# Attention by pairs of heads: one reciprocal and one evacuation for two heads, and three engines' orders by pair

## The chip, the cores and the metric

The kernel runs on one NeuronCore of a Trainium2 chip, in float32 throughout. Five engines work side by side and meet only through semaphores: TensorE (PE, with its weight loads as PEld), VectorE (DVE), ScalarE (ACT), GpSimd (POOL) and SyncE (SP), which issues most DMAs. The metric is the device time of one execution in microseconds.

## The reference, cut to what matters

A trunk of two layers over 256 tokens of width 1024: attention, a two-level mixture of 16 experts, and a gated per-layer embedding. Only the attention is touched. Eight heads attend to their own keys under a dilated mask, and eight others attend twice, over selected blocks and over a window; all come to a softmax over at most 256 keys:

```python
s = jnp.einsum('bgrqd,bgkd->bgrqk', qb, kw).astype(jnp.float32) * scale - m * wdist.astype(jnp.float32)
p = jax.nn.softmax(jnp.where(wok, s, NEG), axis=-1)
o_w = jnp.einsum('bgrqk,bgkd->bgrqd', p.astype(vw.dtype), vw)
...
return g[..., 0:1] * o_cmp + g[..., 1:2] * unblock(o_s) + g[..., 2:3] * unblock(o_w)
```

So a layer has 24 "heads" `HEADS[j]`: j = 0 to 7 of kind "a" (no gate), then 16 of kinds "s" and "w" (gated, so that the scaling multiplies twice). Two neighbouring heads 2n and 2n+1 are pair n; there are 12 pairs.

## The kernel before, in words

Every engine runs a program written out by hand, in order. In the attention loop a head passes through seven steps, on three engines:

- TensorE, `scores(n)` (lines 643 and 645): the score matmuls of both heads of pair n, into PSUM banks 4 to 7 (`4 + j % 4`).
- VectorE, `add_cost(j)` (line 1335): adds the distance costs to the scores of a head and takes the row minimum, two instructions with a read of the accumulator behind each; it raises `costed`.
- ScalarE, `weights(j)` (line 1034): the exponential, two instructions with their sums into `den`; it raises `expd`.
- VectorE, `scale_weights(j)`: a reciprocal of the sums (line 1343) and two multiplications (line 1349); it raises `scaled`.
- TensorE, `turn_weights(j)` (line 660): three transposes into PSUM bank `2 + j % 2`; it raises `turnedP`.
- ScalarE, `evac_weights(j)` (line 1041): copies the transposed weights to SBUF (`prT`); it raises `prT_ready`.
- TensorE, `weigh(n)` (lines 683 to 689): weights times values for both heads of pair n; it raises `summed`.

The orders before: TensorE goes by pair, `turn_weights(2n)`, `scores(n + 2)`, `weigh(n - 1)`, `turn_weights(2n + 1)`. VectorE goes by head: at step j `add_cost(j)`, then `scale_weights(j - 1)`. ScalarE goes by head too: at step j `evac_weights(j - 4)` (`LAG = 4`), then `weights(j)`. Before the loop TensorE has issued `scores(0)`, `scores(1)` and the last value projection (line 505). In the last turn of the loop, parts of the output product (`out_product`, line 707) stand between the transposes; after the loop the rest of it follows, then the normalisation, the router and the experts. SyncE loads the expert weights; at the piece `ATT_PIECES + FIRST_LATE` it waits until the attention is over (line 434), since the buffers behind it overlay the attention's work space.

Of the kernel before, what the change touches and what calls it, by code (L numbers as in the profile page):

```python
# [11 lines left out]
ACT = mybir.ActivationFunctionType  # L12
AX = mybir.AxisListType

P = 128
# [140 lines left out]
class Chain:  # L156
# [17 lines left out]
    cmp_out=1, va_out=1, blk_ready=4, kb_act=4, vs_ready=1, vw_ready=1, gate_act=1, gate_dve=1, qb_dve=1, qb_act=1,  # L174
    gelu_x=1, gelu_t=2, gelu_done=1, qk_act=2, qk_dve=2, kc_ready=2, vc_ready=8, va_act=1, va_dve=1, cscore=1,
    cexp_in=1, cexp=1, cprob=1, cturn=1, cturned=1, score=24, costed=48, expd=48, scaled=24, turnedP=24,
    prT_ready=24, summed=12, oT_dve=2, oT_act=2, wo_out=2, cost_made=16, blk_zero=1, hid_turned=1,
    hidT_ready=1, x_added=4, logitsT=1, bias_out=1, bias_ready=1, logitsT_ready=1, routed=1, rank_in=1, ranked=1, counted=1, gexp_in=1, gexp=1,
    eexp_in=1, eexp=1, route_done=1, picked=PAIRS, pickw_ready=PAIRS - STORED, gathered=2 * PAIRS, xg_ready=2 * PAIRS,
    th_ready=PAIRS, act_ready=PAIRS, act_turned=PAIRS, actT_ready=PAIRS, pick_turned=PAIRS - STORED,  # L180
# [6 lines left out]
def build_trunk(nc, x_in, small_in, parts_in, table_in, fgain_in, w_in, w_out, w_ck1, w_cv1,  # L187
# [3 lines left out]
    with ctx:  # L191
# [21 lines left out]
        ps = ctx.enter_context(nc.psum_tensor("ps", [P, 8, 512], F32))  # L213
# [140 lines left out]
        def cum(l, name, n):  # L354

            return PER_LAYER[name] * l + n
# [35 lines left out]
                   + [(br, i) for i in range(HB // 2) for br in ("s", "w")])  # L392
        HEADS = [(kind, 2 * i + q) for kind, i in PAIRS_H for q in range(2)]
        NHD = len(HEADS)
        LAG = 4

        def pair_tile(n):
            kind, i = PAIRS_H[n]
# [3 lines left out]
        WHOLE = [2, 4, 8, 12]  # L402
# [52 lines left out]
        def pe_layer(pe, l):  # L455
# [195 lines left out]
            def turn_weights(j):  # L651
                pe.wait_ge(s["scaled"], cum(l, "scaled", j + 1))
                if j == 0:
                    pe.wait_ge(s["cexp_in"], cum(l, "cexp_in", 1))
                if j == 1:
                    pe.wait_ge(s["vc_ready"], cum(l, "vc_ready", 8))
                if j >= 2:
                    pe.wait_ge(s["prT_ready"], cum(l, "prT_ready", j - 1))
                for c in range(0, 3 * P, P):
                    m = nc.tensor.transpose(ps[:, 2 + j % 2, c:c + P], pr[:, j % BUF_W, c:c + P], ident)  # L660
                m.then_inc(s["turnedP"], 1)

            def weigh(n):

                kind, i = PAIRS_H[n]
                pe.wait_ge(s["prT_ready"], cum(l, "prT_ready", 2 * n + 2))
                if n == 0:
                    pe.wait_ge(s["va_act"], cum(l, "va_act", 1))
                    pe.wait_ge(s["va_dve"], cum(l, "va_dve", 1))
                tile = pair_tile(n)  # L670
                if n == 2:
                    pe.wait_ge(s["cturned"], cum(l, "cturned", 1))
                if kind == "s" and i == 0:
                    pe.wait_ge(s["oT_dve"], cum(l, "oT_dve", 1))
                if kind == "s" and i == 2:
                    pe.wait_ge(s["oT_act"], cum(l, "oT_act", 1))
                b = (tile // 2) % 2
                c = (tile % 2) * SEQ
                out = [ps[q * HD:(q + 1) * HD, b, c:c + SEQ] for q in range(2)]
                if kind == "s":  # L680
                    for q in range(2):
                        h = 2 * i + q
                        mm(out[q], vbd[:, h // REP, (h % REP) * HD:(h % REP + 1) * HD],
                           pcT[:, h // REP, :], start=True, stop=False)
                for q in range(2):
                    mm(out[q], head_v(2 * n + q, 0), prT[:, (2 * n + q) % 4, 0:SEQ],  # L686
                       start=(kind == "a"), stop=False)
                for q in range(2):
                    m = mm(out[q][:, P:SEQ], head_v(2 * n + q, 1), prT[:, (2 * n + q) % 4, SEQ:3 * P],
                           start=False, stop=(kind != "s"))  # L690
                m.then_inc(s["summed"], 1)

            def turn_compressed():

                pe.wait_ge(s["cprob"], cum(l, "cprob", 1))
                for g in range(KVB):
                    for t in range(TT):
                        at = g * SEQ + t * P
                        m = nc.tensor.transpose(ps[:, 1, at:at + P],
                                                pc[:, t, g * REP:(g + 1) * REP, :]  # L700
                                                .rearrange("p h c -> p (h c)"), ident)
                m.then_inc(s["cturn"], 1)

            def out_product(t, half, k0=0, k1=KT):

                for k in range(k0, k1):
                    m = mm(ps[:, 4 + 2 * t + half, :], hT[:, k, t * P:(t + 1) * P], slot8(P_WO0 + half)[:, k, :],  # L707
                           start=(k == 0), stop=(k == KT - 1))
                return m

            LAST = NHD // 2 - 1
            for n in range(NHD // 2):
                turn_weights(2 * n)
                if n + 2 < NHD // 2:
                    scores(n + 2)
                if n >= 1:
                    weigh(n - 1)
                if n == 1:
                    turn_compressed()
                if n == LAST:  # L720
                    arrived(P_WO0)
                    pe.wait_ge(s["costed"], cum(l, "costed", 2 * (NHD - BUF_S + 1)))
                    pe.wait_ge(s["oT_act"], cum(l, "oT_act", 1))
                    pe.wait_ge(s["oT_dve"], cum(l, "oT_dve", 2))
                    out_product(0, 0, 0, 2)
                turn_weights(2 * n + 1)
            out_product(0, 0, 2, 3)
            weigh(LAST)
            out_product(0, 0, 3, 6)

# [227 lines left out]
        def act_layer(act, l):  # L958
# [68 lines left out]
            def weights(j):  # L1027

                for t in range(TT):
                    act.wait_ge(s["costed"], cum(l, "costed", 2 * j + t + 1))  # L1030
                    if j >= BUF_W and t == 0:
                        act.wait_ge(s["turnedP"], cum(l, "turnedP", j - BUF_W + 1))
                    c, n = (0, P) if t == 0 else (P, SEQ)
                    A(pr[:, j % BUF_W, c:c + n], cost[:, j % BUF_S, c:c + n], ACT.Exp, scale=-1.0,  # L1034
                      bias=low[:, j, t:t + 1], accum_out=den[:, j, t:t + 1]).then_inc(s["expd"], 1)

            def evac_weights(j):
                act.wait_ge(s["turnedP"], cum(l, "turnedP", j + 1))
                if j >= 4:
                    act.wait_ge(s["summed"], cum(l, "summed", j // 2 - 1))  # L1040
                A(prT[:, j % 4, :], ps[:, 2 + j % 2, 0:3 * P], ACT.Copy).then_inc(s["prT_ready"], 1)

            def evac_out(m):
                act.wait_ge(s["summed"], cum(l, "summed", WHOLE[m]))
                A(hT[:, 2 * m:2 * m + 2, :], ps[:, m % 2, :].rearrange("p (i n) -> p i n", i=2), ACT.Copy
                  ).then_inc(s["oT_act"], 1)

            for step in range(NHD + LAG):
                if step >= LAG:
                    evac_weights(step - LAG)  # L1050
                if step < NHD:
                    weights(step)
                if step == 0:
                    act.wait_ge(s["cexp_in"], cum(l, "cexp_in", 1))
                    A(cs[:], cs[:], ACT.Exp, scale=-1.0).then_inc(s["cexp"], 1)
                if step == LAG + 3:
                    act.wait_ge(s["cturn"], cum(l, "cturn", 1))
                    A(pcT[:], ps[:, 1, :].rearrange("p (g n) -> p g n", g=KVB), ACT.Copy
                      ).then_inc(s["cturned"], 1)
                if step == 2 * WHOLE[1] + LAG + 1:  # L1060
                    evac_out(1)
            evac_out(3)

# [168 lines left out]
        def dve_layer(dve, l, c):  # L1232
# [103 lines left out]
                                           tb[:, h, SEQ - n:SEQ], 1.0, 3.0e38, ALU.add, ALU.min,  # L1336
                                           low[:, j, t:t + 1]).then_inc(s["costed"], 1)

            def scale_weights(j):

                kind, h = HEADS[j]
                dve.wait_ge(s["expd"], cum(l, "expd", 2 * (j + 1)))
                c.add(V.reciprocal(wgt[:, j, :], den[:, j, :]))
                c.wait()
                for t in range(TT):
                    lo, n = (0, P) if t == 0 else (P, SEQ)
                    br = 3 * h + (1 if kind == "s" else 2)
                    two = (None,) if kind == "a" else (gate[:, t, br:br + 1],)
                    ins = V.tensor_scalar(pr[:, j % BUF_W, lo:lo + n], pr[:, j % BUF_W, lo:lo + n], wgt[:, j, t:t + 1],
                                          *two, *((ALU.mult,) if kind == "a" else (ALU.mult, ALU.mult)))  # L1350
                ins.then_inc(s["scaled"], 1)
# [38 lines left out]
                                ).then_inc(s["cprob"], 1)  # L1390

            compressed_costs()
            for step in range(NHD + 1):
                if step < NHD:
                    add_cost(step)
                if step >= 1:
                    scale_weights(step - 1)
                if step == 2:
                    compressed_weights()
                if step == 3:  # L1400
                    used(dve, l, P_VA)
                    V.tensor_copy(va[:, 1, :], ps[:, 1, :]).then_inc(s["va_dve"], 1)
                if step == 2 * WHOLE[0] + 4:
                    evac_out(0)
                if step == 2 * WHOLE[2] + 4:
                    evac_out(2)
            def add_out(t, half):
                if t:
# [423 lines left out]
```

## Time and profile before

| | |
|---|---|
| three timed runs, median (lowest to highest) | 843.59 us (842.85 to 843.92) |
| the profiled execution: time, and its span | 843.76 us, 841.7 us |
| mean granted TensorE clock of the profiled execution | 0.997 |
| busy share of the span: PE, DVE, ACT | 97%, 32%, 18% |

The span runs from the first to the last instruction in the profile; about 2.1 us of the execution lie outside it. A share of the whole span says little of the attention loop, which is about 35 us in each of the two layers.

### The profile page before, as it was taken

To read this page: it belongs to the slowest core of one execution; us is meant where nothing else is said; L and a number is where in the kernel's file an instruction comes from. 1 tells how busy PE (TensorE), PEld (TensorE's weight loads), DVE (VectorE), ACT (ScalarE), POOL (GpSimd) and SP (SyncE) were. 2 spreads that over 40 slices of the span, in tenths; PEclk is the share of its full clock that TensorE was granted. 3 is DMA by queue.
4 is the path that set the end of the run, shared out by engine and by line. 5 is a ranking of instruction groups with operands and counts; after the bars stand their busy time and mean duration, and the time that the engine had idled before them with its cause. 6 is when DMAs were issued, how large, how long until landed. Compare 5 with 4: busy or idle time off the path is not lost.

```text
span 841.7 us, 10326 instructions
## 1 busy us (share of the span) xinstructions
PE 819.3 (97%) x4222; PEld 443.3 (53%) x4222; DVE 270.3 (32%) x864; ACT 149.7 (18%) x409; POOL 19.1 (2%) x26
## 2 busy tenths in 40 slices
PE   6999999999999999999999999998999999999996
PEld 5988564444444434434488865544443344434342
DVE  2410592232111243233252128614211122414234
ACT  2010392210000010002211008703000010000111
POOL 1000000000001010000000000000000000100000
PEclk9999999999999999999999999999999999999998
DMA  9975314849999999999545832094999999999901
GB/s 362 406 295 210 128 69 183 331 193 420 431 430 426 427 426 425 427 428 422 224 170 200 353 136 101 2 385 164 379 426 430 427 426 426 424 426 428 421 15 50
DMA packets 21649, 262.10 MB, mean 311 GB/s; under 512 B 3069, under 2 KB 3069, under 8 KB 6112
## 3 DMA queue, kind: packets, MB, share of 16 engines
q1 hardware_dynamic: 19296, 254.72, 73.3%
q10 hardware_dynamic: 1152, 5.24, 1.5%
q0 software_dynamic: 1152, 1.46, 0.5%
q8 instruction: 34, 0.56, 0.3%
q14 instruction: 15, 0.12, 0.0%
HBM read 259.95 MB, written 4.19 MB: 314 GB/s over the span
## 4 chain that ended last, share of the span: by engine, by line
PE 92%; DVE 2%; issue 2%; ACT 2%; DMA 1%; POOLq 0%; POOL 0%; SPq 0%; DVEq 0%; ACTq 0%
PE ps L842 26%; PE ps L881 13%; PE ps L498 11%; PE ps L796 7%; PE ps L707 7%; PE ps L935 5%; PE ps L505 4%; PE ps L805 4%; PE ps L522 4%; PE ps L660 2%; PE ps L686 1%; PE ps L773 1%; PE ps L576 1%; PE ps L645 1%; PE ps L816 1%
## 5 line engine op out<-in xcount | busy, mean ns | idle before, releaser
L842 PE MATMUL ps<-ring,work 128*64 128x512 f32 x736 | 160.7, 592 | 0.0
L842 PEld LDWEIGHTS ps<-ring,work 128*64 128x64 f32 x736 | 52.6, 137 | 104.2 <-issue 104.0
L498 PE MATMUL ps<-hT,ring 128*128 128x256 f32 x416 | 90.7, 380 | 0.0
L498 PEld LDWEIGHTS ps<-hT,ring 128*128 128x128 f32 x416 | 78.7, 190 | 11.4 <-issue 0.8
L796 PEld LDWEIGHTS ps<-work,hT 128*128 128x128 f32 x512 | 59.0, 191 | 12.6 <-issue 12.6
L881 PE MATMUL ps<-ring,work 128*64 128x512 f32 x288 | 64.0, 596 | 0.0
L796 PE MATMUL ps<-work,hT 128*128 128x128 f32 x512 | 62.6, 277 | 0.0
L707 PE MATMUL ps<-ring,hT 128*128 128x512 f32 x128 | 57.2, 597 | 0.0
L935 PE MATMUL ps<-ring,hT 128*128 128x512 f32 x128 | 55.4, 592 | 0.0
L881 PE MATMUL ps<-work 128*64 128x512 f32 x224 | 49.8, 595 | 0.0
L1034 ACT ACTIVATE work<-work 128x128 f32<-128x128 f32 x96 | 42.8, 449 | 11.7 <-DVE work L1335 11.7
L1616 DVE COPY work<-ps 128x512 f32<-128x512 f32 x16 | 11.1, 693 | 99.0 <-PE ps L881 99.0
L935 PEld LDWEIGHTS ps<-ring,hT 128*128 128x128 f32 x128 | 24.2, 190 | 30.1 <-issue 30.1
L1605 DVE TENSOR_TENSOR work<-work,ps 128x512 f32<-128x512 f32 x16 | 11.0, 690 | 88.5 <-PE ps L842 88.5
L881 PEld LDWEIGHTS ps<-ring,work 128*64 128x64 f32 x288 | 19.8, 137 | 36.9 <-issue 36.4
L505 PE MATMUL ps<-ring,hT 128*128 128x512 f32 (+1 forms) x128 | 37.7, 447 | 0.0
L707 PEld LDWEIGHTS ps<-ring,hT 128*128 128x128 f32 x128 | 23.5, 190 | 26.6 <-issue 26.5
L1096 ACT ACTIVATE work<-ps 128x512 f32<-128x512 f32 x16 | 9.6, 599 | 155.0 <-PE ps L842 155.0
L1601 DVE SCALAR_TENSOR_TENSOR work<-work,ps 128x512 f32<-128x512 f32 x16 | 11.0, 690 | 80.8 <-ACT work L1096 80.8
L805 PE MATMUL ps<-work 128*128 128x512 f32 x80 | 36.9, 600 | 0.0
L1098 ACT ACTIVATE work<-ps 128x512 f32<-128x512 f32 x16 | 9.6, 598 | 149.4 <-PE ps L816 149.4
L842 PE MATMUL ps<-costs,work 128*64 128x512 f32 x160 | 36.0, 592 | 0.0
(215 smaller groups left out, 787.4 us busy)
## 6 DMA issues: line engine op xcount, KB each, us to landing
ring<-w_expert_up_dram SPq DMA_DIRECT2D x24, 2048.0 KB, 22.6
ring<-w_expert_gate_dram SPq DMA_DIRECT2D x22, 2048.0 KB, 19.6
ring<-w_expert_down_dram SPq DMA_DIRECT2D x18, 2048.0 KB, 28.5
work<-w_expert_down_dram SPq DMA_DIRECT2D x14, 2048.0 KB, 22.2
ring<-w_in_dram SPq DMA_DIRECT2D x9, 2048.0 KB, 12.9
costs<-w_expert_gate_dram SPq DMA_DIRECT2D x6, 2048.0 KB, 25.6
ring<-w_out_dram SPq DMA_DIRECT2D x4, 2048.0 KB, 9.2
work<-w_expert_gate_dram SPq DMA_DIRECT2D x4, 2048.0 KB, 19.6
```

Of the source, the lines that this page charges most:

```text
L498: m = mm(ps[:, bank, c:c + SEQ], w[:, k, col:col + P], hT[:, k, :], start=(k == 0), stop=(k == KT - 1))
L505: m = mm(ps[:, bank, c:c + n], hT[:, k, t * P:(t + 1) * P], w[:, k, col:col + n], start=(k == 0), stop=(k == KT - 1))
L522: m = mm(ps[:, bank, c + t * P:c + (t + 1) * P], *((wk, hk) if b < 3 else (hk, wk)), start=(k == 0), stop=(k == KT - 1))
L660: m = nc.tensor.transpose(ps[:, 2 + j % 2, c:c + P], pr[:, j % BUF_W, c:c + P], ident)
L707: m = mm(ps[:, 4 + 2 * t + half, :], hT[:, k, t * P:(t + 1) * P], slot8(P_WO0 + half)[:, k, :], start=(k == 0), stop=(k == KT - 1))
L796: m = mm(ps[:, 2 + k // 4, (k % 4) * P:(k % 4 + 1) * P], rows[:, t, k * P:(k + 1) * P], pick[:, t, :], start=(t == 0), stop=(t == 1))
L805: mm(ps[:, SCATTER_BANKS[n], :], pickT[:, t, :], y[:, half * 512:(half + 1) * 512], start=True, stop=True).then_inc(s["scattered"], 1)
L842: m = mm(ps[a * CAP:(a + 1) * CAP, b, :], xg[:, k, a * CAP:(a + 1) * CAP], w2[:, a, kp, :], start=(k == 0), stop=(k == KT - 1))
L881: m = mm(ps[a * CAP:(a + 1) * CAP, 5 + half, :], actT[:, f, a * CAP:(a + 1) * CAP], w2[:, a, f, :], start=(f == 0), stop=(f == FT - 1))
L935: m = mm(ps[:, n, :], hT[:, k, t * P:(t + 1) * P], w[:, k, :], start=(k == 0), stop=(k == KT - 1))
L1034: A(pr[:, j % BUF_W, c:c + n], cost[:, j % BUF_S, c:c + n], ACT.Exp, scale=-1.0, bias=low[:, j, t:t + 1], accum_out=den[:, j, t:t + 1]).th ...
L1616: V.tensor_copy(y[:, 512:1024], ps[:, 6, :]).then_inc(s["y_dve"], 1)
```

## The change

Both heads of a pair share one reciprocal (of four columns instead of two) and one evacuation (768 columns over PSUM banks 2 and 3 instead of 384 from one). VectorE's and ScalarE's loops go by pair. On TensorE `weigh(n - 1)` moves behind `turn_weights(2n + 1)`; before the first transpose of a pair it now waits until the evacuation of the whole pair before it is done (`prT_ready` counts pairs).

```diff
-        LAG = 4
+        LAG = 2
+        TURNS = NHD // 2
...
                 if j >= 2:
-                    pe.wait_ge(s["prT_ready"], cum(l, "prT_ready", j - 1))
+                    pe.wait_ge(s["prT_ready"], cum(l, "prT_ready", j // 2))
...
-                if n >= 1:
+                if n == LAST:
                     weigh(n - 1)
-                if n == 1:
-                    turn_compressed()
-                if n == LAST:
                     arrived(P_WO0)
...
-                    out_product(0, 0, 0, 2)
+                    out_product(0, 0, 0, 1)
                 turn_weights(2 * n + 1)
-            out_product(0, 0, 2, 3)
+                if 1 <= n < LAST:
+                    weigh(n - 1)
+                if n == 1:
+                    turn_compressed()
+            out_product(0, 0, 1, 3)
...
+            def evac_weights(n):
+
+                act.wait_ge(s["turnedP"], cum(l, "turnedP", 2 * n + 2))
+                if n >= 2:
+                    act.wait_ge(s["summed"], cum(l, "summed", n - 1))
+                b = 2 * (n % 2)
+                A(prT[:, b:b + 2, :], ps[:, 2:4, 0:3 * P], ACT.Copy).then_inc(s["prT_ready"], 1)
...
+            for n in range(TURNS + LAG):
+                if n >= LAG:
+                    evac_weights(n - LAG)
+                if n < TURNS:
+                    weights(2 * n)
+                    weights(2 * n + 1)
...
+            def scale_weights(n):
+
+                j0 = 2 * n
+                dve.wait_ge(s["expd"], cum(l, "expd", 2 * (j0 + 2)))
+                c.add(V.reciprocal(wgt[:, j0:j0 + 2, :], den[:, j0:j0 + 2, :]))
+                c.wait()
+                scale_head(j0)
+                scale_head(j0 + 1)
...
-            for step in range(NHD + 1):
-                if step < NHD:
-                    add_cost(step)
-                if step >= 1:
-                    scale_weights(step - 1)
+            for n in range(TURNS + 1):
+                if n < TURNS:
+                    add_cost(2 * n)
+                    add_cost(2 * n + 1)
+                if n >= 1:
+                    scale_weights(n - 1)
```

What stands on VectorE in the loop, from `add_cost(4)` on, before (line 1335 is `add_cost`, 1343 the reciprocal, 1349 the two multiplications; the names in square brackets are the semaphores waited for):

```order
L1335 ISA work<-ps,costs 128x128 [waits l_expd,l_score]
L1335 ISA work 128x1
L1335 ISA work<-ps,costs 128x256
L1335 ISA work 128x1
L1343 RECIPROCAL work<-work 128x2 [waits l_expd]
L1349 TENSOR_SCALAR work<-work 128x128 [waits l_chain_dve]
L1349 TENSOR_SCALAR work<-work 128x256
```

The first four rows are head 4, the last three head 3, and the next head's rows follow. The same place on VectorE in the changed kernel, where line 1340 is `add_cost`, 1348 the reciprocal and 1360 the multiplications:

```order
L1340 ISA work<-ps,costs 128x128 [waits l_expd,l_score]
L1340 ISA work 128x1
L1340 ISA work<-ps,costs 128x256
L1340 ISA work 128x1
L1340 ISA work<-ps,costs 128x128 [waits l_expd,l_score]
L1340 ISA work 128x1
L1340 ISA work<-ps,costs 128x256
L1340 ISA work 128x1
L1348 RECIPROCAL work<-work 128x4 [waits l_expd]
L1360 TENSOR_SCALAR work<-work 128x128 [waits l_chain_dve]
L1360 TENSOR_SCALAR work<-work 128x256
```

Heads 4 and 5 of pair 2 now stand ahead of the reciprocal and the multiplications of heads 2 and 3 of pair 1 (those of head 3, two more rows of line 1360, follow). Before, head 2 was scaled ahead of `add_cost(4)`.

On TensorE one turn of the loop before, from `turn_weights(6)` on (line 660 transposes, 643 and 645 scores, 686 and 689 weigh):

```order
L660 MATMUL ps<-tab,work 128x128 [waits l_prT_ready,l_scaled]
L660 MATMUL ps<-tab,work 128x128 x2
L643 MATMUL ps<-work 128x128 [waits l_costed]
L643 MATMUL ps<-work 128x128
L645 MATMUL ps<-work 128x256 x2
L686 MATMUL ps<-work 64x256 [waits l_cturned,l_prT_ready]
L686 MATMUL ps<-work 64x256
L689 MATMUL ps<-work 64x128 x2
L660 MATMUL ps<-tab,work 128x128 [waits l_prT_ready,l_scaled]
```

And in the changed kernel (lines one higher), the same turn:

```order
L661 MATMUL ps<-tab,work 128x128 [waits l_prT_ready,l_scaled]
L661 MATMUL ps<-tab,work 128x128 x2
L644 MATMUL ps<-work 128x128 [waits l_costed]
L644 MATMUL ps<-work 128x128
L646 MATMUL ps<-work 128x256 x2
L661 MATMUL ps<-tab,work 128x128 [waits l_prT_ready,l_scaled]
L661 MATMUL ps<-tab,work 128x128 x2
L687 MATMUL ps<-work 64x256 [waits l_cturned,l_prT_ready]
```

The transposes of head 7 have moved ahead of `weigh(2)`; the scores of pair 5 still stand behind the transposes of head 6.

## Rows read from the trace of the kernel before

**Rows 1.** The profile's page: span; busy us (share of span) xinstructions by engine.
```profile
span 841.7 us, 10326 instructions
PE 819.3 (97%) x4222; PEld 443.3 (53%) x4222; DVE 270.3 (32%) x864; ACT 149.7 (18%) x409; POOL 19.1 (2%) x26
```

**Rows 2.** Chain of waits, both layers' loops: start us, us, engine and line.
```profile
101.81 0.33 PE ps L660 x3
...
121.78 0.55 DVE work L1335 x4
...
136.50 18.22 PE ps L707 x42
...
511.62 0.33 PE ps L660 x3
...
546.31 18.22 PE ps L707 x42
```

**Rows 3.** Timeline, TensorE at the loop's start: start us, us, engine, line, operation.
```profile
101.64 0.49 PE L660 MATMUL ps<-tab,work 128*128 128x128 f32 x3
102.06 0.49 PE L643 MATMUL ps<-work 64*128 64x128 f32 x4
102.92 0.88 PE L660 MATMUL ps<-tab,work 128*128 128x128 f32 x6
```

**Rows 4.** Timeline of VectorE, ScalarE there; idle before it <- releaser in brackets.
```profile
102.17 0.49 ACT L1041 ACTIVATE work<-ps 128x384 f32<-128x384 f32 x1 [1.46 <-PE ps L660]
103.02 0.29 DVE L1335 CUSTOM_DVE_ANT_0 work<-ps,costs 128x128 f32<-128x128 f32 x1 [0.49 <-PE ps L645]
103.58 0.08 DVE L1335 DVE_READ_ACCUMULATOR2_ANT work<- 128x1 f32 x1
103.58 0.16 DVE L1343 RECIPROCAL work<-work 128x2 f32<-128x2 f32 x1
103.73 0.30 PEld L643 LDWEIGHTS ps<-work 64*128 64x128 f32 x4 [0.17 <-DVE work L1335]
103.78 0.55 DVE L1349 TENSOR_SCALAR work<-work 128x128 f32<-128x128 f32 x2
```

**Rows 5.** Timeline, one gated head on VectorE and on ScalarE, later in the loop.
```profile
118.33 0.40 ACT L1034 ACTIVATE work<-work 128x128 f32<-128x128 f32 x1
119.02 0.28 DVE L1335 CUSTOM_DVE_ANT_0 work<-ps,costs 128x128 f32<-128x128 f32 x1
119.21 0.48 ACT L1041 ACTIVATE work<-ps 128x384 f32<-128x384 f32 x1
119.58 0.16 DVE L1343 RECIPROCAL work<-work 128x2 f32<-128x2 f32 x1
119.58 0.40 ACT L1034 ACTIVATE work<-work 128x128 f32<-128x128 f32 x1
119.77 0.67 DVE L1349 TENSOR_SCALAR work<-work 128x128 f32<-128x128 f32 x2
120.36 0.28 DVE L1335 CUSTOM_DVE_ANT_0 work<-ps,costs 128x128 f32<-128x128 f32 x1
```

**Rows 6.** Timeline, TensorE at the loop's end.
```profile
129.37 0.65 PE L686 MATMUL ps<-work 128*64 128x256 f32 x4 [0.72 <-ACT work L1041]
130.17 1.14 PE L660 MATMUL ps<-tab,work 128*128 128x128 f32 x6
130.76 0.31 PEld L660 LDWEIGHTS ps<-tab,work 128*128 128x128 f32 x3 [0.28 <-issue]
131.30 0.65 PE L683 MATMUL ps<-work,vbd 128*64 128x256 f32 x4
136.44 2.84 PE L707 MATMUL ps<-ring,hT 128*128 128x512 f32 x6
```

**Rows 7.** Stretches: us, busy us by engine, then PEclk, DMA share, GB/s.
```profile
126.00:130.00 4.00, 3.28 (x34) 2.05 (x30) 3.89 (x22) 3.43 (x14) 0.00 (x0) 1.00 0.00 0
835.00:841.70 6.70, 0.00 (x0) 0.00 (x0) 2.98 (x7) 0.72 (x1) 0.93 (x1) 0.64 0.21 78
```

More of the change, by code:

```diff
@@ L176 @@
     cexp_in=1, cexp=1, cprob=1, cturn=1, cturned=1, score=24, costed=48, expd=48, scaled=24, turnedP=24,
-    prT_ready=24, summed=12, oT_dve=2, oT_act=2, wo_out=2, cost_made=16, blk_zero=1, hid_turned=1,
+    prT_ready=12, summed=12, oT_dve=2, oT_act=2, wo_out=2, cost_made=16, blk_zero=1, hid_turned=1,
     hidT_ready=1, x_added=4, logitsT=1, bias_out=1, bias_ready=1, logitsT_ready=1, routed=1, rank_in=1, ranked=1, counted=1, gexp_in=1, gexp=1,
@@ L665, in weigh @@
                 kind, i = PAIRS_H[n]
-                pe.wait_ge(s["prT_ready"], cum(l, "prT_ready", 2 * n + 2))
+                pe.wait_ge(s["prT_ready"], cum(l, "prT_ready", n + 1))
                 if n == 0:
@@ L1035, in weights @@
                       bias=low[:, j, t:t + 1], accum_out=den[:, j, t:t + 1]).then_inc(s["expd"], 1)
[L1037 to L1041, printed above, removed]
+            def evac_weights(n):
[4 more added lines that the diff above has]
+                A(prT[:, b:b + 2, :], ps[:, 2:4, 0:3 * P], ACT.Copy).then_inc(s["prT_ready"], 1)
             def evac_out(m):
@@ L1046, in evac_out @@
                   ).then_inc(s["oT_act"], 1)
-            for step in range(NHD + LAG):
-                if step >= LAG:
-                    evac_weights(step - LAG)
-                if step < NHD:
-                    weights(step)
-                if step == 0:
+            for n in range(TURNS + LAG):
[4 more added lines that the diff above has]
+                    weights(2 * n + 1)
+                if n == 0:
                     act.wait_ge(s["cexp_in"], cum(l, "cexp_in", 1))
                     A(cs[:], cs[:], ACT.Exp, scale=-1.0).then_inc(s["cexp"], 1)
-                if step == LAG + 3:
+                if n == LAG + 1:
                     act.wait_ge(s["cturn"], cum(l, "cturn", 1))
@@ L1059, in act_layer @@
                       ).then_inc(s["cturned"], 1)
-                if step == 2 * WHOLE[1] + LAG + 1:
+                if n == WHOLE[1] + LAG + 1:
                     evac_out(1)
@@ L1337, in add_cost, with scale_head @@
                                            low[:, j, t:t + 1]).then_inc(s["costed"], 1)
-            def scale_weights(j):
+            def scale_weights(n):
[5 more added lines that the diff above has]
+                scale_head(j0 + 1)
+            def scale_head(j):
                 kind, h = HEADS[j]
-                dve.wait_ge(s["expd"], cum(l, "expd", 2 * (j + 1)))
-                c.add(V.reciprocal(wgt[:, j, :], den[:, j, :]))
-                c.wait()
                 for t in range(TT):
@@ L1392, in dve_layer @@
             compressed_costs()
-            for step in range(NHD + 1):
-                if step < NHD:
-                    add_cost(step)
-                if step >= 1:
-                    scale_weights(step - 1)
-                if step == 2:
+            for n in range(TURNS + 1):
[4 more added lines that the diff above has]
+                    scale_weights(n - 1)
+                if n == 1:
                     compressed_weights()
-                if step == 3:
                     used(dve, l, P_VA)
                     V.tensor_copy(va[:, 1, :], ps[:, 1, :]).then_inc(s["va_dve"], 1)
-                if step == 2 * WHOLE[0] + 4:
+                if n == WHOLE[0] + 2:
                     evac_out(0)
-                if step == 2 * WHOLE[2] + 4:
+                if n == WHOLE[2] + 2:
                     evac_out(2)
```

## The prediction

> **What bounds the kernel now.** I began with the page, for the share of each engine: TensorE is busy for 97% of the 841.7 us span and VectorE for 32% [rows 1]. Over the whole span TensorE is the bound, but the change touches only the attention loop, so I went to the chain of waits for that stretch. The loop goes from the first transposes at 101.81 to the output product that runs without a break from 136.50, which is 34.69 us; in the second layer it goes from 511.62 to 546.31, again 34.69 us [rows 2]. So one layer can be worked out and doubled. Inside the loop the chain leaves TensorE: from about 121 us it runs through VectorE's cost additions [rows 2]. No engine bounds the loop alone.
>
> Next I read the timeline for what each engine needs per pair.
> - TensorE: the first transposes of the loop start at 101.64, the scores behind them at 102.06, the next transposes at 102.92 [rows 3]. So transposes of one head take 0.42 and the scores of a pair 0.86. Weighing takes 0.80 (129.37 to 130.17) [rows 6]. Sum for a pair without compressed values: 0.42 + 0.86 + 0.42 + 0.80 = 2.50 us.
> - VectorE, gated head: the additions run from 119.02 to 119.58, which is 0.56; the reciprocal holds the queue to 119.77, 0.19; the multiplications to 120.36, 0.59 [rows 5]. That is 1.34 a head, 2.68 a pair.
> - ScalarE: weights from 118.33 to the evacuation at 119.21, 0.88; evacuation to 119.58, 0.37 [rows 5]. That is 1.25 a head, 2.50 a pair.
>
> The loop's pace in fact: the transposes of head 0 start at 101.64 [rows 3], those of head 22 at 130.76 [rows 6]. That is 29.12 us for 11 pairs, 2.65 a pair. The three engines are so nearly balanced that the pace is the throughput of the busiest, not a latency. The reader is to see that this needs slack: the scores run two pairs ahead, and VectorE scales head j - 1 before it needs anything that TensorE issues behind the transposes of head j - 1.
>
> **The change part by part.**
>
> *Reciprocals.* 24 become 12 in a layer. Each costs VectorE 0.19 [rows 5]; four columns instead of two I take at no more than the one of two, 0.19, with two of the old, 0.38, as upper bound. VectorE's work for a gated pair falls to 2.49 us.
>
> *Evacuations.* 24 of 384 columns become 12 of 768. No such form is in the trace. One lasts 0.48, and what follows starts 0.37 later [rows 5]. Two of the starts, 0.74, is the lower bound, two whole durations, 0.96, the upper; I take 0.74, since the row shows the fixed part lying under the next instruction. ScalarE thus gains nothing.
> The Trainium skill (VectorE: DVE Perf Modes, section The TRN2 errata) says that VectorE and ScalarE pay a fixed cost with each instruction, which a larger tile pays once, and lists 172 cycles at 1.2 GHz for ScalarE from PSUM. By that page an estimate would be 0.14 us for each of the 12 evacuations dropped, 1.7 us of ScalarE a layer, and 840.3 us if ScalarE set the pace throughout; by the row it is nothing. The sum below uses the row.
>
> *VectorE's order, which I think decides.* It now has `add_cost(2n+4)` and `add_cost(2n+5)` ahead of the scaling of pair n + 1. The scores for those additions are `scores(n + 2)`, which TensorE issues behind `turn_weights(2n)`; and `turn_weights(2n+2)` needs the scaling. So each turn of the loop is a closed ring: transposes, scores, additions of two heads, reciprocal, one head's multiplications, next transposes. Before, head 2n + 2 was scaled ahead of `add_cost(2n+4)`, and the ring was open. Its length, from rows:
> - transposes to scores, 0.42 [rows 3];
> - scores to VectorE's start: 102.06 to 103.02, where VectorE was idle and waited for just this, 0.96 [rows 3, 4];
> - additions of two heads, 2 x 0.56 = 1.12 [rows 5];
> - reciprocal 0.20 (103.58 to 103.78) [rows 4];
> - multiplications of the first head to their end: 0.55 without gate [rows 4], 0.67 with [rows 5];
> - VectorE to TensorE: the accumulator read ends at 103.66, the waiting weight load starts at 103.73, 0.07 [rows 4].
>
> That is 3.32 us without gate, 3.44 with. Against 2.65 a pair the ring binds: TensorE (2.50) and VectorE (2.49) both wait in every turn.
>
> *The wait for the whole pair's evacuation* does not come on top. The transposes of head 2n - 1 start right behind the scores (102.92, which is 0.10 ahead of VectorE's start at 103.02) [rows 3, 4]. ScalarE's evacuation began 0.53 after the start of its transposes (101.64 to 102.17) [rows 3, 4], so at +0.43 from VectorE's start, and it ends at +1.17 to +1.39. The next transposes come at +1.12 + 0.20 + 0.55 + 0.07 = +1.94 at the earliest. It hides under the additions and would cost only if it lasted over about 1.5 us. The moved `weigh(n - 1)`, 0.80, fills TensorE's wait; VectorE's copies of finished outputs stand in its own wait. Costed at nothing.
>
> *The end of the loop.* There are no scores for the last two turns, so the ring runs from head 0 to head 20: three turns without gate, seven with. 3 x 3.32 + 7 x 3.44 = 34.04, so the transposes of head 20 start at 101.64 + 34.04 = 135.68. VectorE's last additions began 2.06 earlier (1.12 + 0.20 + 0.67 + 0.07), at S = 133.62. ScalarE then evacuates from S + 0.43, and with 0.74 and two times 0.88 has the last exponentials at S + 2.93; 0.04 for the step to VectorE (my estimate, below the 0.07 above), reciprocal 0.20, multiplications 0.67 and 0.07 give the transposes of head 22 at S + 3.91 = 137.53. Before it was 130.76. From there TensorE has the same work as before: the transposes, 0.42, and then 5.14 from `weigh(10)` to the next output products (131.30 to 136.44) [rows 6]; which output products stand ahead of head 23 changes, not their number. The loop ends at 137.53 + 0.42 + 5.14 = 143.09 against 136.44: 6.65 us later.
>
> *What follows* starts with the loop's end on TensorE [rows 2], and SyncE's loads for the later buffers wait for the same end, so the delay is passed on whole. Two layers: 2 x 6.65 = 13.3 us. On the profiled execution's 843.76 us (0.17 us above the median of 843.59, so the same) that is **857.1 us**.
>
> **The rivals.**
> - *Faster:* fewer instructions free VectorE, and the ring stays open enough. For it: the chain passes through VectorE in the middle of the loop [rows 2]. If all 12 dropped reciprocals counted, 12 x 0.19 x 2 = 4.6 us, 839.2; if only those in the stretch from 121 to 126 us, where four heads lie, two of them, 2 x 0.19 x 2 = 0.8, 843.0. I put it at 841. Against it: the ring would have to be shorter than 2.65, that is 0.67 less than I add up, and the additions alone are 1.12. This decides: the place of the additions ahead of the scaling. The fixed cost that the skill's VectorE page tells of works in this direction.
> - *No change:* the ring through the evacuation sets the pace. Transposes 0.42, scores 0.86, 0.53 to the evacuation, 0.74 to 0.96 for it: 2.55 to 2.77 a pair, which against 2.65 over ten pairs and two layers is -2 to +2.4 us, some 844. It needs VectorE out of the ring, which the order speaks against.
> - *Much slower:* TensorE's clock falls in the loop because it now waits in every turn. In 126 to 130 us it was busy for 3.28 of 4.00 us, with an idle 0.72 us, and had the full 2.4 GHz (granted 1.00) [rows 6, 7]. A lower grant, 0.64 as a mean, stands only in the last 6.7 us, where it did nothing [rows 7]. After the change it would be busy for 2.50 of 3.4 us. If it ran at 1.2 GHz throughout, 2.50 would become 5.00 and set the pace: 10 x (5.0 - 3.4) x 2 = 32 us more, about 889.
> The Trainium skill (TensorE: Matmul & The Clock Gate, section A second HAM failure mode) tells of a kernel whose short gaps between groups of matmuls made the clock swing between its two levels. By it 889 would be the far end; the row with its gap and full clock speaks against it here.
>
> **How the numbers follow.** Ring as added up: 0.91. Faster: 0.04. No change: 0.02. Clock: 0.03. What is unsure in the ring: a reciprocal of four columns could hold 0.19 longer, +3.8 over twenty turns; the step to TensorE could be 0.07 to 0.27 (a weight load was seen to wait 0.28 for nothing named [rows 6]), +4; start-to-start overlap of the additions and multiplications could take 0.1 off a turn, -2; the end of the loop is good to 1 us a layer, -2 to +2. Not all at once: 852 to 863 us for eight in ten, which is the likeliest case's own range. This kernel's measurement can tell about 0.2%, 1.7 us, from no change: faster 0.04, same 0.02, slower 0.94.
>
> **What would show it.** Right: VectorE idle ahead of nearly every pair's first addition, waiting for the scores (line 646), some 0.9 us in about ten turns a layer; TensorE idle ahead of the first transposes of a pair, waiting for the multiplications (line 1360); 24 reciprocals and 24 evacuations of 0.8 to 0.95 us; a loop of about 41 us. Wrong: if ScalarE's evacuation is what the first transposes wait for, the second ring binds; if the distance from one pair's additions to the next is near 2.65 us, I have read the order wrongly; if the granted clock in the loop is under 1.00, the clock adds to it.

## The result and the profile after

The changed kernel takes 857.83 us (median of 5 runs, 857.68 to 858.82) against 843.0 us before (5 runs); the ratio is 1.0175, with a 95% interval of 1.0161 to 1.0189. It is slower by 14.8 us; 857.1 was forecast, 13.3 more than the 843.76 from which the forecast counted. The profiled execution spans 856.0 us, 14.3 us more than before.

The page of the changed kernel answers [rows 1]. VectorE's and ScalarE's busy times are 1.9 and 1.2 us lower, TensorE's is 2.7 us higher, and the span is 14.3 us longer. Most of the time went into waiting.

```profile
span 856.0 us, 10258 instructions
PE 822.0 (96%) x4222; PEld 442.7 (52%) x4222; DVE 268.4 (31%) x840; ACT 148.5 (17%) x385; POOL 19.1 (2%) x26
```

The chain of waits of the changed kernel, for one turn of the loop (start us, us, engine and line; 661 transposes, 644 and 646 scores, 1340 additions, 1348 reciprocal, 1360 multiplications), answers [rows 2]:

```profile
104.51 0.55 PE ps L661 x3
105.06 0.42 PE ps L644 x4
105.48 0.48 PE ps L646 x4
...
106.16 0.98 DVE work L1340 x7
107.14 0.10 DVE work L1348
...
107.47 0.36 DVE work L1360
...
107.87 0.55 PE ps L661 x3
```

The reader is to see that the chain passes round the same five steps in every turn, from transposes to transposes in 3.36 us, and that nothing of ScalarE is in it. In the gated turns the same walk takes 3.48 (transposes at 111.24 and at 114.72).

The timeline of that turn, with the waits in brackets, answers [rows 3, 4]:

```profile
104.51 0.55 PE L661 MATMUL ps<-tab,work 128*128 128x128 f32 x3 [1.48 <-DVE work L1360]
104.99 0.49 PE L644 MATMUL ps<-work 64*128 64x128 f32 x4
105.84 0.55 PE L661 MATMUL ps<-tab,work 128*128 128x128 f32 x3
105.94 0.29 DVE L1340 CUSTOM_DVE_ANT_0 work<-ps,costs 128x128 f32<-128x128 f32 x1 [1.03 <-PE ps L646]
106.43 0.81 ACT L1045 ACTIVATE work<-ps 128x768 f32<-128x768 f32 x1 [0.81 <-PE ps L661]
```

TensorE waits for VectorE's multiplications, VectorE for TensorE's scores, and ScalarE for TensorE: each engine is idle in the same turn. Over the whole run, by line: for the reciprocal and the evacuation the count, then ns min/median/max; below them what ended VectorE's idle time ahead of its additions (the scores, line 646) and TensorE's ahead of its transposes (the multiplications, line 1360), in us and times:

```profile
L1348 DVE RECIPROCAL work<-work x24: 171/174/179, 96.3 to 553.8; 128x4 f32<-128x4 f32 x24
L1045 ACT ACTIVATE work<-ps x24: 811/811/815, 103.1 to 558.1; 128x768 f32<-128x768 f32 x24
  PE ps L646: 15.7, 20
  DVE work L1360: 32.2, 42
```

VectorE waited 20 times for the scores, ten in each layer, 0.79 us each. The transposes' entries of 32.2 us hold weight loads and matmuls together, so they are not a sum of lost time.

The end of the loop, in the timeline of the changed kernel, answers [rows 6], and one stretch of the table with the granted clock (after the five engines' busy time) answers [rows 7]:

```profile
135.63 1.13 PE L661 MATMUL ps<-tab,work 128*128 128x128 f32 x6 [0.37 <-DVE work L1360]
136.65 0.18 DVE L1348 RECIPROCAL work<-work 128x4 f32<-128x4 f32 x1 [0.50 <-ACT work L1036]
136.79 0.81 ACT L1045 ACTIVATE work<-ps 128x768 f32<-128x768 f32 x1 [0.17 <-PE ps L661]
137.75 0.52 PE L661 MATMUL ps<-tab,work 128*128 128x128 f32 x3 [0.19 <-ACT work L1045]
143.34 2.84 PE L708 MATMUL ps<-ring,hT 128*128 128x512 f32 x6
```

```profile
119.50:130.00 10.50, 8.96 (x76) 5.46 (x74) 7.61 (x39) 8.15 (x28) 0.00 (x0) 1.00 0.01 2
```

The loop starts at 101.20 here and ends at 143.34: 42.14 us against 34.80 before, 7.34 more in each layer. The clock stayed at 2.4 GHz (granted 1.00).

To compare kernels whose loads happened to come a little earlier or later, I use one length in every profile: from the start of the compressed scores to the first transposes of the normalised rows behind the output products. It is 63.22 us before (91.34 to 154.56) and 70.57 in the changed kernel (90.90 to 161.47), in both layers.

### The profile page after: what moved, and what is told of

Same layout as the page of the kernel before. It is cut to its first block, busy times and chain, and to the rows that moved or that the text cites. A ratio compares the mean times of both kernels' runs of the same rounds, so it can differ in the third digit from the quotient of the medians.

```text
span 856.0 us, 10258 instructions
## 1 busy us (share of the span) xinstructions
PE 822.0 (96%) x4222; PEld 442.7 (52%) x4222; DVE 268.4 (31%) x840; ACT 148.5 (17%) x385; POOL 19.1 (2%) x26
## 4 chain that ended last, share of the span: by engine, by line
PE 90%; DVE 5%; issue 3%; ACT 1%; DMA 1%; POOLq 0%; POOL 0%; SPq 0%; DVEq 0%; ACTq 0%
PE ps L844 26%; PE ps L883 13%; PE ps L499 11%; PE ps L798 7%; PE ps L708 7%; PE ps L937 5%; PE ps L506 4%; PE ps L807 4%; PE ps L523 4%; DVE work L1340 2%; PE ps L661 2%; PE ps L646 1%; PE ps L644 1%; DVE work L1360 1%; PE ps L775 1%
## 5 line engine op out<-in xcount | busy, mean ns | idle before, releaser
L661 PE MATMUL ps<-tab,work 128*128 128x128 f32 x144 | 26.0, 289 | 13.6 <-DVE work L1360 12.9
L1101 ACT ACTIVATE work<-ps 128x512 f32<-128x512 f32 x16 | 9.6, 599 | 155.0 <-PE ps L844 155.0
```

## The experiments

The times before stand beside each kernel's own runs on the same chip, 843.4 us for the first four kernels (16 runs), 843.35 for the next four (15 runs) and 843.63 for the last (9 runs).

**The ring opened on TensorE.** One move against the changed kernel:

```diff
-                turn_weights(2 * n)
                 if n + 2 < NHD // 2:
                     scores(n + 2)
+                turn_weights(2 * n)
```

> The changed kernel with one move on TensorE: the scores of pair n + 2 stand ahead of the transposes of head 2n instead of behind them. Ring theory (transposes, scores, two additions, reciprocal, multiplications, transposes set the pace): the ring is open, since the scores no longer wait for the scaling of the pair whose transposes they followed; the pace falls back to TensorE's 2.50 to 2.93 us of work a pair, the loop to about 34.5 us, the kernel to 842 us (840.5 to 844). Rival, the wait for a whole pair's evacuation is what costs: that wait is still there, 855 us or more. Rival, TensorE moves weigh behind the second transposes and this alone costs: still there, 855 us or more.

Measured: 843.48 us, ratio 1.0005 (0.9995 to 1.0015). The stretch is 63.51 us. All of the loss is gone, with the waits for a whole pair's evacuation and the place of `weigh` as in the changed kernel, so in this order neither of these costs what was lost. The move also takes the scores out from between the transposes and the evacuation of a pair, so this kernel alone doesn't clear the evacuation; the kernels with VectorE's order alone and with the evacuation by head do that below. The 24 reciprocals and 24 evacuations that are saved (12 of each in a layer) bring nothing that the time shows: the kernel is as fast as before, not faster. The chain shows why; in the middle of the loop it is TensorE's work without a gap:

```profile
116.96 0.43 PE ps L646 x4
117.39 0.81 PE ps L661 x6
118.21 0.58 PE ps L684 x4
118.79 0.43 PE ps L687 x4
```

TensorE had been as good as full before the change too. The table of stretches from 110 to 120 us, with TensorE's busy time right behind the stretch's length, first before and then with the scores first:

```profile
110.00:120.00 10.00, 9.94 (x89) 6.22 (x86) 9.71 (x53) 10.00 (x40) 0.00 (x0) 1.00 0.01 2
110.00:120.00 10.00, 10.00 (x93) 6.63 (x92) 9.61 (x50) 9.93 (x36) 0.00 (x0) 1.00 0.01 2
```

In its last turns, from about 120 to 125.5 us, the chain of this kernel still runs through VectorE.

**VectorE's order alone.** The kernel before, with `scale_weights(n)` by pair and VectorE's loop of the change; nothing else.

> The kernel before with VectorE's part of the change alone: one reciprocal for two heads, both additions of a pair ahead of the scaling of the pair before it; TensorE and ScalarE as before, evacuation by head. Ring theory: the ring is closed by VectorE's order alone, 3.36 us a turn without gate and 3.48 with, 857 us (855 to 859). Rival, the evacuation by pair or TensorE's new order costs: 843 us, or 839 to 843 with the reciprocals saved.

Measured: 857.0 us, ratio 1.0151 (1.0131 to 1.0171); the stretch 70.48 us. VectorE's order is enough to bring the whole loss, with evacuation by head and TensorE's order as before.

**VectorE by head, the rest by pair.** The changed kernel with VectorE's `scale_weights(j)` and its loop of before.

> The changed kernel with VectorE by head again as before (a reciprocal for each head, head j - 1 scaled right behind the additions of head j); TensorE and ScalarE by pair. Ring theory: the ring is open, about 844 us (842 to 847; the whole pair's evacuation can cost up to 0.1 us a turn). Rival, evacuation by pair or TensorE's order costs: 855 us or more.

Measured: 847.12 us, ratio 1.0044 (1.0028 to 1.0059); the stretch 65.54 us, 2.3 more than before. The large loss is gone, as it should be, but the time lies just above the range that I expected, and the interval leaves no doubt that it is slower than before. The chain names a second ring, through the evacuation:

```profile
108.42 0.82 ACT work L1045
109.24 0.14 issue
109.37 0.52 PE ps L661 x3
109.89 0.42 PE ps L644 x4
110.31 0.43 PE ps L646 x4
110.75 0.49 PE ps L661 x3
111.24 0.02 issue
111.26 0.82 ACT work L1045
```

It goes round in 2.84 us. I had put this ring at 2.55 to 2.77 against the pace of 2.65, and so at no cost. What I left out stands in the rows: 0.14 from ScalarE to TensorE, and 0.52 instead of 0.42 for the first transposes behind a wait; the evacuation, 0.82, lies within its bounds. From 114.11 on the chain twice takes a longer way, from the evacuation through ScalarE's exponentials and VectorE, 5.9 us for two pairs. So the wait for a whole pair's evacuation costs something where the scores stand between the transposes of a pair.

**One head's additions in the ring instead of two.** Against the changed kernel, on VectorE:

```diff
                 if n < TURNS:
                     add_cost(2 * n)
-                    add_cost(2 * n + 1)
                 if n >= 1:
                     scale_weights(n - 1)
+                if n < TURNS:
+                    add_cost(2 * n + 1)
```

> The changed kernel with one move on VectorE: the scaling of pair n - 1 stands between the additions of the two heads of pair n, so one head's additions (0.56 us) are in the ring instead of two. Ring theory: 0.56 us less in each of 20 turns, 2.80 us without gate and 2.92 with, 857.8 - 11.2 = 846.6 us (845 to 849, since TensorE's own 2.93 us in turns with compressed values comes near). Rival, VectorE's throughput sets the pace: its work is the same, 857.8 us. Rival, the evacuation: 857.8 us.

Measured: 849.46 us, ratio 1.0068 (1.0053 to 1.0084); the stretch 66.36 us, 4.2 less than in the changed kernel instead of the 5.6 expected. The direction and most of the size are as the ring has them, and the time is 0.5 us over the range; a cause that left VectorE's order out would give 857.8. Of the missing 1.4 us a layer, 0.7 lie in four turns in which TensorE doesn't wait at all: the one with the transposes of the compressed weights takes 3.09 us, and three with compressed values 3.05, 3.03 and 3.08. There TensorE's own work is longer than the ring, and longer than the 2.93 that I gave it. Two neighbouring turns on TensorE, the first behind a wait and the second not:

```profile
116.83 0.55 PE L661 MATMUL ps<-tab,work 128*128 128x128 f32 x3 [0.25 <-DVE work L1360]
119.88 0.55 PE L661 MATMUL ps<-tab,work 128*128 128x128 f32 x3
```

Another 0.6 lies at the loop's end. From the transposes of head 20 to those of head 22 it is 2.72 us (131.87 to 134.59) instead of 2.12 in the changed kernel. The additions of the last head now stand behind the scaling of pair 10, and the exponentials and the last scaling wait for them:

```profile
131.41 0.98 DVE work L1360 x3
132.39 0.22 DVE work L1340 x2
...
133.03 0.59 ACT work L1036 x2
...
133.65 0.19 DVE work L1348
...
133.87 0.68 DVE work L1360 x2
...
134.59 0.55 PE ps L661 x3
```

**The reciprocal twice, in the ring and behind it.** Two kernels: in one the reciprocal of each pair stands twice ahead of the multiplications, in the other an extra one stands behind them.

```diff
                 c.add(V.reciprocal(wgt[:, j0:j0 + 2, :], den[:, j0:j0 + 2, :]))
                 c.wait()
+                c.add(V.reciprocal(wgt[:, j0:j0 + 2, :], den[:, j0:j0 + 2, :]))
+                c.wait()
```

And in the other:

```diff
                 scale_head(j0)
                 scale_head(j0 + 1)
+                if 1 <= n < TURNS - 2:
+                    c.wait()
+                    c.add(V.reciprocal(cw[:, 0:4], den[:, j0:j0 + 2, :].rearrange("p j t -> p (j t)")))
```

> The changed kernel with each pair's reciprocal done twice, one behind the other, ahead of the multiplications (the second writes the same values). Ring theory: the reciprocal is in the ring, so each of 20 turns and the end of the loop are longer by its 0.20 us hold of VectorE: 857.8 + 4.0 to 4.8 = 862.2 us (861 to 863.5), although VectorE is idle for some 0.9 us in each turn. Rival, VectorE is not in what sets the pace, and its idle time takes the extra work up: 857.8 us.

> The changed kernel with the same extra reciprocal (of nine of the twelve pairs a layer, into a tile that nobody reads) behind the multiplications instead of ahead of them. Ring theory: there it falls into VectorE's wait for the next scores and costs nothing, 857.8 us (857 to 858.8). Rival, VectorE's throughput sets the pace: 9 x 2 x 0.20 = 3.6 us more, 861.4 us.

Measured: 863.86 us (ratio 1.0244, 1.0229 to 1.026) in the ring, and 857.98 us (ratio 1.0169, 1.0153 to 1.0184) behind it. The same kind of instruction costs nothing where VectorE waits anyway; ahead of the multiplications each one lengthens the turn. The stretch with the extra one behind is 70.58 us, as in the changed kernel. With it in the ring the second layer's stretch is 72.71 us, 2.14 more than in the changed kernel, which is ten times the 0.21 by which the second one follows the first:

```profile
107.67 0.17 DVE L1348 RECIPROCAL work<-work 128x4 f32<-128x4 f32 x1
107.88 0.18 DVE L1350 RECIPROCAL work<-work 128x4 f32<-128x4 f32 x1
108.09 1.01 DVE L1362 TENSOR_SCALAR work<-work 128x128 f32<-128x128 f32 x4
```

The first layer's stretch is 73.78 us, 1.07 more than the second's, and that is not the reciprocal; it is told below, under what was not expected. The median of 863.86 lies over the upper edge of 863.5, the profiled execution at 862.74 within the range. The two longest of the four, 864.99 and 865.25, had a mean granted clock of 0.993 against 0.995 in the other two and 0.997 to 0.999 in the changed kernel. A lower clock fits the excess, but no profile of the two longest is there to show where it fell.

**The evacuation by head again**, two of 384 columns, in the changed kernel.

> The changed kernel with the evacuation by head again (two of 384 columns, one behind the other, each with its own wait on TensorE's side); VectorE by pair and TensorE's order as changed. Ring theory: the evacuation is not in the ring, 857.8 us (856.5 to 859; the end of the loop, where one transposition waited for an evacuation, can win a few tenths). Rival, the whole pair's evacuation adds to the loss: 2 us or more faster, 856 or less.

Measured: 857.33 us, ratio 1.016 (1.0145 to 1.0175); the stretch 70.36 us, 0.2 less. The evacuation by pair is no part of the loss but for the end of the loop: from the transposes of head 20 to those of head 22 it is 1.86 us here (135.81 to 137.67) and 2.12 in the changed kernel, where the transposes waited 0.19 for it (at 137.75 above).

**A kernel that keeps the shared reciprocal.** Two steps on top of the scores first. In the first, `scores(2)` stands in the middle of the last value projection, and VectorE's copy of the second half of the values comes one turn later.

```diff
-            tokens(1, 0, w, 0, 512, 1).then_inc(piece_used, 1)
+            tokens(1, 0, w, 0, 512, 1, 0, 4)
+            scores(2)
+            tokens(1, 0, w, 0, 512, 1, 4).then_inc(piece_used, 1)
...
+                if n == 2:
                     used(dve, l, P_VA)
                     V.tensor_copy(va[:, 1, :], ps[:, 1, :]).then_inc(s["va_dve"], 1)
```

> The kernel with the scores first, and more of it: the scores of pair 2 stand in the middle of the last value projection, so VectorE can add their costs while TensorE projects, and VectorE's copy of the second half of the values moves one turn later, behind the scaling of pair 1, so that it doesn't hold VectorE for 2.2 us. In the kernel with the scores first TensorE still lost about 0.7 us at the loop's start and 1 to 2 us in its last turns, behind VectorE. Theory, VectorE's late start is what the last turns wait for: 1 to 1.5 us a layer, 840.5 to 842 us, faster than the kernel before. Rival, the last turns wait for something else (the end of the pipeline has no scores left to fill TensorE): 843 us, the same as before.

Measured: 842.97 us, ratio 0.9998 (0.9989 to 1.0007): no change, the rival. The stretch is 63.24 us, 0.27 less than with the scores first. The last turns still waited for VectorE (0.65 us ahead of the transposes of head 20). So in the second step TensorE got other work there (cut; the rest of the output product moves along, and the evacuation is by head as in the kernel above):

```diff
+                if n == LAST - 1:
+                    arrived(P_WO0)
+                    pe.wait_ge(s["costed"], cum(l, "costed", 2 * (NHD - BUF_S + 1)))
+                    pe.wait_ge(s["oT_dve"], cum(l, "oT_dve", 1))
+                    out_product(0, 0, 0, 2)
                 turn_weights(2 * n)
...
-                if n == WHOLE[2] + 2:
+                if n == TURNS:
                     evac_out(2)
```

> The kernel with the scores ahead of the last projection, with three more moves for its last turns, where TensorE waited for some 1.7 us a layer: the first two steps of the output product stand ahead of the transposes of head 20, where that wait was; VectorE's copy of the third finished output (0.67 us, ahead of the last additions before) comes last; the evacuation is by head again. One reciprocal for two heads stays. Theory, the last turns wait for VectorE and TensorE has other work to do there: 1 to 2 us a layer less than the kernel with the scores ahead of the projection, 839 to 841 us, faster than the kernel before by 0.3% or more. Rival, the work taken forward is missing later, where it hid the last evacuation: 842 to 843 us, the same as before.

Measured: 840.19 us, ratio 0.9962 (0.9949 to 0.9976). This beats the kernel before, and so the changed one. The stretch is 61.93 us (second layer 61.91), 1.3 less than before in each layer. Its chain at the end of the loop is TensorE alone (line 710 is the output product, 663 the transposes, 692 the end of weighing):

```profile
127.87 0.22 PE ps L692 x4
128.09 1.91 PE ps L710 x4
130.00 0.66 PE ps L663 x6
...
131.47 0.48 PE ps L663 x3
```

Three edits were made at once (the products, the copy, the evacuation by head), so what each brings alone isn't told apart. No run makes the same moves with a reciprocal for each head, so it isn't shown either that the shared reciprocal has a part in the gain.

## Why the prediction was right, and where its sizes were off

- **The ring**, the step that decided, held: kernels that open, close, shorten and lengthen it by moves on one engine each follow it in direction and, but for the 1.4 us a layer told above, in size. It was put at 3.32 and 3.44 us a turn and took 3.36 and 3.48. The undersized term is the first: from waiting transposes to the scores it is 0.48 (104.51 to 104.99), not the 0.42 read at the loop's start [rows 3], where the first weight load lay 0.4 us ahead of the transposes (in the kernel before it started at 101.2, they at 101.64) and not beside them, as behind a wait. The other terms together came out 0.02 shorter, so a turn is 0.04 longer; ten turns and two layers make 0.8 us of it.
- **The end of the loop** was undersized too. From the transposes of head 20 to those of head 22 it took 2.12 us (135.63 to 137.75), not 1.85. VectorE's last reciprocal waited for the exponentials a little longer, and then the transposes waited for the evacuation of pair 10. With the evacuation by head the same way takes 1.86, so the evacuation by pair is what was missed here. Two layers make 0.5 us.
- Together these are 1.3 of the 1.4 us by which 2 x 6.65 = 13.3 falls short of 2 x 7.34 = 14.7. That 857.1 lies only 0.7 us off the measured 857.83 is in part luck: the forecast counted from 843.76, and the runs before that stand beside the changed kernel have a median of 843.0.
- **The evacuation, costed at nothing**: right in the turns of the ring, where it began 0.49 us after VectorE's start and was over before the multiplications were; wrong in the last turn (0.2 us a layer, by the kernel with evacuation by head). Its form took 811 ns, within the bounds of 0.74 to 0.96, where 0.74 was taken. ScalarE gained nothing that the time shows.
- **The reciprocal** of four columns took 174 ns and held the queue 0.20, the value taken.
- **What bounded the loop before.** The prediction gave TensorE 2.50 us a pair and found no engine alone in the lead. The 2.50 leaves out the turns with compressed values; with them TensorE was busy for 9.94 of 10.00 us in the middle of the loop, so it set the pace there, with VectorE and ScalarE close behind. The sum doesn't hang on this, since it takes only the pace of 2.65 from before.
- **The rivals.** With the ring open the saved instructions brought no gain in the time, as the kernel with the scores first shows, since TensorE then sets the pace in the middle of the loop. The Trainium skill (VectorE: DVE Perf Modes, section The TRN2 errata) has a fixed cost go with each instruction. The trace agrees, with 174 ns for a reciprocal of four columns and 160 for one of two, but no run here shows a gain in the time from it. The rival through the evacuation was priced at no change; by the kernel with VectorE by head it would have given 847, so that price was too low by some 3 us.
- **The clock** stayed at full in the changed kernel, as the row of before suggested. But the mechanism is real, as the next but one section tells.

## What to carry to other kernels

When work is regrouped on an engine that runs in order, ask for each group what now stands ahead of it in the queue, and what released that: two things grouped together wait for the later one's input. If that input is issued behind a consumer of the group, the loop has become a ring, and its length, added up from starts in the timeline with the steps between engines, is the new pace wherever it is longer than the busiest engine's work. Here the loss went away with the grouping kept, when the input was issued earlier.

## What the runs showed of the hardware that was not expected

In the kernel with the reciprocal twice, TensorE's granted clock fell in the first layer. The table of stretches of that kernel (us, busy us by engine, granted clock, DMA share, GB/s):

```profile
100.00:103.00 3.00, 2.34 (x16) 1.23 (x14) 1.80 (x8) 0.62 (x1) 0.00 (x0) 1.00 0.49 115
104.00:107.40 3.40, 3.36 (x16) 2.05 (x18) 1.29 (x9) 0.94 (x6) 0.00 (x0) 0.50 0.95 402
109.00:112.00 3.00, 2.38 (x22) 1.32 (x20) 1.90 (x13) 2.81 (x10) 0.00 (x0) 1.00 0.00 0
```

A grant of 0.50 is 1.2 GHz. Just before, TensorE had waited 1.69 us for the multiplications, and the transposes behind that wait took 0.90 us instead of 0.55:

```profile
104.04 0.90 PE ps L661 x3
```

That turn took 4.65 us (104.04 to 108.69) and the same turn of the second layer 3.58, which is the 1.07 us by which the first layer is longer. In the second layer the same wait of 1.69 us was followed by transposes of 0.55, and in the changed kernel a wait of 1.48 at the same place left the clock at 1.00. So a wait of this kind can bring the clock down but need not, and what decides stays open. The Trainium skill (TensorE: Matmul & The Clock Gate, section A second HAM failure mode) tells of clock swings that come with short gaps between groups of matmuls; this profile shows one such swing, in one turn of one layer.
